# The scores of two heads by two matmuls on 64 partitions each, with the queries unpadded in one buffer

### What does this kernel compute?

```python
def gqa_blocks(q, k, v):
    b, s, _, d = q.shape                      # s = 4096, d = 64
    nq = s // Q_BLOCK
    scale = d ** -0.5
    qb = q.reshape(b, nq, Q_BLOCK, N_KV_HEADS, Q_PER_KV, d).transpose(1, 0, 2, 3, 4, 5)

    def attend(q_blk):
        sc = jnp.einsum('bqkgd,bskd->bkgqs', q_blk, k).astype(jnp.float32) * scale
        p = jax.nn.softmax(sc, axis=-1).astype(v.dtype)
        return jnp.einsum('bkgqs,bskd->bqkgd', p, v)
...
        q = apply_axial_rope(rmsnorm(q.reshape(b, s, N_Q_HEADS, HEAD_DIM), q_norm[l]), cos, sin)
        k = apply_axial_rope(rmsnorm(k.reshape(b, s, N_KV_HEADS, HEAD_DIM), k_norm[l]), cos, sin)
```

### What was edited?

Both query heads of a pair are written by one instruction into `AT[:, c, :]`, one on each half of the partitions. The two zero fills and the use of `vn` for queries go. Each score matmul reads 64 partitions of `KT` and of `AT` instead of 128. The number of matmuls, their 512 columns, their PSUM banks and all waits stay.

```diff
-                e.memset(AT[64:128, 0:4, :], 0.0)
-                e.memset(vn[0:64, :, :], 0.0)
                 for c in range(4):
                     rope_mul(("q", tb, c), ("q", tb, c), 56, t)
-                    e.tensor_tensor(out=AT[0:64, c, :], in0=mxf[0][0:64, :], in1=mxf[2][0:64, :], op=ALU.mult)
-                    e.tensor_tensor(out=vn[64:128, c, :], in0=mxf[0][64:128, :], in1=mxf[2][64:128, :], op=ALU.mult
+                    e.tensor_tensor(out=AT[:, c, :], in0=mxf[0], in1=mxf[2], op=ALU.mult
                                     ).then_inc(s["qb"], T.up("qb", tb, c))
...
                             p = free("qk", tb, hp, kb)
-                            e.matmul(p[:, 0, :], lhsT=KT[:, kb * 128:(kb + 1) * 128], rhs=AT[:, hp, :],
+                            e.matmul(p[:, 0, :], lhsT=KT[0:64, kb * 128:(kb + 1) * 128], rhs=AT[0:64, hp, :],
                                      start=True, stop=True)
-                            e.matmul(p[:, 1, :], lhsT=KT[:, kb * 128:(kb + 1) * 128], rhs=vn[:, hp, :],
+                            e.matmul(p[:, 1, :], lhsT=KT[64:128, kb * 128:(kb + 1) * 128], rhs=AT[64:128, hp, :],
                                      start=True, stop=True).then_inc(s["qk"], T.up("qk", tb, hp, kb))
```

### Where does the old version spend its time?

The page is one execution under the profiler, slowest core; times in us unless marked ns, Lnnn a source line. Parts: engine busy times, 40 slices in busy tenths (PEclk is TensorE's granted clock), DMA queues, the critical chain, the costliest instruction groups (busy, mean ns, idle before and its releaser), DMA issues.

```text
span 3237.8 us, 33567 instructions; the slowest of 8 cores (3218.2 to 3237.8 us)
## 1 busy us (share of the span) xinstructions
PE 2577.4 (80%) x11832; PEld 1114.0 (34%) x11832; DVE 1052.9 (33%) x1306; ACT 1079.9 (33%) x1575; POOL 311.0 (10%) x365
## 2 busy tenths in 40 slices
PE   1979797979788887479769779869679769678878
PEld 1434343434333443223224323324223334222333
DVE  2141414232333324331431431532431532422432
ACT  1121212122221212259121359221369222378221
POOL 1202010111101020000011000011000011000110
PEclk7989898989898998789889889989889989889989
DMA  9949494958778695710469410569310579310684
GB/s 181 141 96 135 90 135 97 136 99 110 99 98 107 94 115 99 118 23 7 72 91 140 91 30 7 83 89 138 78 30 11 84 94 135 59 30 10 103 100 71
DMA packets 376209, 285.46 MB, mean 88 GB/s; under 512 B 7920, under 2 KB 354160, under 8 KB 376048
## 3 DMA queue, kind: packets, MB, share of 16 engines
q0 software_dynamic: 357552, 227.69, 54.4%
q1 hardware_dynamic: 18496, 55.62, 5.3%
HBM read 489.98 MB, written 16.78 MB: 157 GB/s over the span
## 4 chain that ended last, share of the span: by engine, by line
PE 54%; DMA 13%; DVE 11%; ACT 11%; issue 9%; another core or an unknown queue 2%; POOL 1%; ACTq 0%; DVEq 0%; SPq 0%; POOLq 0%
PE pa L806 23%; PE pb L818 14%; ACT mx L549 7%; DMA wun<-wu 6%; DMA wun<-w_pr 3%; PE pa L907 2%; DVE hT L598 2%; PE pb L961 2%; PE pa L961 2%; PE pa L792 2%; DVE sg L736 1%; DVE mx L622 1%; PE pa L858 1%; PE pb L929 1%
## 5 line engine op out<-in xcount | busy, mean ns | idle before, releaser
L806 PE MATMUL pa<-hT,wun 128*128 128x512 bf16 x4224 | 945.7, 386 | 68.0 <-DMA wun<-wu 43.7
L806 PEld LDWEIGHTS pa<-hT,wun 128*128 128x128 bf16 x4224 | 415.5, 99 | 595.4 <-issue 125.4
L818 PE MATMUL pb<-wd,AT 128*128 128x512 bf16 x2112 | 461.3, 379 | 20.9 <-DVE AT L606 20.9
L606 DVE TENSOR_TENSOR AT<-sg,pa 128x512 bf16<-128x512 f32 x264 | 181.6, 688 | 833.8 <-ACT sg L476 833.8
L476 ACT ACTIVATE sg<-pa 128x512 f32<-128x512 f32 x264 | 157.7, 597 | 728.2 <-PE pa L806 728.1
L549 ACT ACTIVATE mx<-pa 128x1024 bf16<-128x1024 f32 x352 | 367.6, 1174 | 19.9 <-PE pa L921 19.7
L818 PEld LDWEIGHTS pb<-wd,AT 128*128 128x128 bf16 x2112 | 204.9, 98 | 267.6 <-issue 26.5
L410 POOL DMA_DIRECT2D wun<-wg x132 | 116.5, 883 | 1305.6 <-PE pa L806 764.7
L792 PE MATMUL pa<-ident,htok 128*128 128x128 bf16 x784 | 77.7, 259 | 198.3 <-DVE htok L592 140.0
L929 PE MATMUL pb<-mx,VA 128*128 128x512 bf16 x512 | 195.8, 382 | 21.9 <-ACT mx L549 21.9
L931 PE MATMUL pb<-mx,VB 128*128 128x512 bf16 x512 | 196.1, 383 | 0.0
(11 more groups left out here) (123 smaller groups left out, 2255.1 us busy)
## 6 DMA issues: line engine op xcount, KB each, us to landing
wun<-wg POOLq DMA_DIRECT2D x132, 512.0 KB, 9.7
wun<-wu POOLq DMA_DIRECT2D x132, 512.0 KB, 11.9
wun<-w_bg POOLq DMA_DIRECT2D x24, 1024.0 KB, 9.3
xr<-xin SPq DMA_DIRECT2D x32, 512.0 KB, 3.5
wun<-w_pr POOLq DMA_DIRECT2D x24, 512.0 KB, 10.8
wd<-wd POOLq DMA_DIRECT2D x4, 2816.0 KB, 50.4
wun<-w_kkv POOLq DMA_DIRECT2D x8, 1024.0 KB, 13.2
x1s<-xr SPq DMA_DIRECT2D x16, 512.0 KB, 2.7
```

The lines of the kernel that those rows point to most:

```text
L606: e.tensor_tensor(out=AT[:, j, :], in0=sg[j % 2][:, :], in1=p[:, 1, :], op=ALU.mult).then_inc(s["at"], T.up("at", t, j))
L806: i = e.matmul(p[:, a, :], lhsT=weights(key, 8)[:, k, c * 128:(c + 1) * 128], rhs=hT[:, k, :], start=(k == 0), stop=(k == 7))
L818: i = e.matmul(p[:, a, :], lhsT=AT[:, j, b * 128:(b + 1) * 128], rhs=wd[:, j, a * 512:(a + 1) * 512], start=(j == 0), stop=(j == NJ - 1))
```

### How fast was the old version?

| | |
|---|---|
| time, median of 3 runs | 3247.97 us (3241.34 to 3257.19) |
| the profiled execution | 3239.33 us, span 3237.8 us on the slowest core |
| PE busy | 2577.4 us (80%) |
| ACT busy | 1079.9 us (33%) |
| DVE busy | 1052.9 us (33%) |
| exponentials, L549 on `pa` and `pb` | 367.6 + 187.7 us, 512 of them |
| granted PE clock, mean by core | 0.906 to 0.908 of full speed |
| chain that ended last | PE 54%, DMA 13%, DVE 11%, ACT 11%, issue 9% |

### What happened to the run time?

The edit hardly moved the run time (-0.34%).

| | before | after |
|---|---|---|
| time, median of 13 runs each | 3246.48 us | 3237.03 us |
| ratio of after to before | | 0.9966 (95% interval 0.9955 to 0.9978) |
| profiled execution | 3239.33 us | 3233.96 us |
| PE busy | 2577.4 us | 2545.3 us |
| DVE busy | 1052.9 us | 1028.1 us |

The ratio times 3246.48 us is 11 us less (7 to 15 us). The medians count every run; the ratio leaves out runs in which one half of the chip was slower than the other. The busy time of TensorE can't be compared to the microsecond: the page before lists 11832 matmuls, the page after 11603 of as many, for instance 4133 of the 4224 of the feed-forwards' line.

The account below looks back on a forecast made before the run. ScalarE was taken to bound attention at full clock, 0.90 us per exponential. Savings of about 3.4 us and 3 us from scores and 5.5 us from the write, summed as 5 to 12 us, gave 3239 us, range 3215 to 3285 us.

Parts of the forecast that it names:

- the write: Ahead of the exponentials: one query write of about 0.69 us replaces two, on the path 8 times, saving some 5.5 us.
- the scores: Score matmuls in attention: faster pairs save about 3.4 us at head-pair starts and say 3 us at the slow clock.
- ScalarE sets the pace of attention: Attention at full clock: ScalarE needs 0.90 us per exponential, 512 times, more than TensorE's 0.86 us per key block.
- TensorE would need 0.65 us per key block instead of 0.86: Attention's key blocks: two score matmuls side by side take some 0.22 us instead of 0.43, so TensorE needs 0.65 us.
- the large saving that ScalarE was to hide: TensorE's drop from 0.86 to 0.65 us per key block, claimed off the path because ScalarE still wants 0.90 us.
- the starts of the pairs of heads: At 16 starts ScalarE sat idle 1.32 us; score pairs faster by 0.21 us save about 3.4 us in all.
- the slow clock: Start of each tile, where ScalarE waits for scores: a few microseconds more saved, say 3 us.
- the zero fills were off the path: VectorE's query preparation: removing the fills gains nothing, since behind them it waited 2.61 us for ScalarE anyway.
- The feared fall of the clock: Inside attention: less busy TensorE is granted half clock, 1.28 us a block, costing about 97 us over half the blocks.
- The prediction's way to the other side: Half clock inside attention for half of 512 blocks, time near 3340 us; chance of slower by over 0.5% was 0.20.

### Why was the prediction right, with one step that was wrong?

The forecast was 3239 us, a gain of 5 to 12 us and most likely no change beyond 0.5%; measured were 3237.03 us and a ratio of 0.9966 (0.9955 to 0.9978), 11 us. The range, 3215 to 3285 us, would have held without any gain as well, so it is the terms of the sum that have to be judged: the write 5.5 us expected and 5.5 us measured, the scores 3.4 + 3 us expected and 3.4 us measured in all.

**Main cause.** The change takes time off where ScalarE waits, and leaves the pace of attention alone. Writing a pair of queries in one instruction of 0.69 us instead of two took 5.5 us off (199.5 to 194.0 us from the first query matmul to the first exponential, four tiles), and the scores took 3.4 us off the stretch of the exponentials (488.2 to 484.8 us). With the single write alone the ratio was 0.9984 (0.9969 to 0.9998) and the first stretch 193.3 us; with the 64-partition matmuls alone it was 1.000 (0.9988 to 1.0013), the first stretch 199.3 us and the exponentials 486.4 us. The write is thus the larger part. The two parts make 8.9 us in the traces; the other 2 us of the measured 11 are within its interval and have no cause shown.

**That ScalarE sets the pace of attention was right.** An exponential of 128x1024 starts every 0.90 us in both kernels (1999.02 to 2001.73 us before, 1911.50 to 1914.21 us after, three each), and its record grows from one to the next as it falls behind. ScalarE's busy time did not change (1079.9 and 1080.2 us). With half of its work left out (only one head of each pair gets its exponential), the stretch of the exponentials of the kernel before fell from 488.2 to 455.3 us, and TensorE's steps add up to 0.87 us a block.

**That TensorE would need 0.65 us per key block instead of 0.86 was wrong.** The prediction took the two matmuls of a pair to run side by side in 0.22 us and counted a step of 0.43 us saved by half. They do start within 0.01 us of each other (at the full clock nearly all of 3878 recorded pairs of the 8 cores are 3 to 4 ns apart), and two such pairs in a row are 0.22 us apart. But each pair stands between value matmuls on 128 partitions. At both changes the weight load is recorded at the new matmul itself and not during the one ahead: the step was 0.31 us into the pair and 0.32 to 0.33 us out of it, against 0.21 to 0.22 us between matmuls of one height. Two extra 0.1 us eat the 0.215 us that the pair saves: 0.86 us a block after, 0.87 us before. This is shown by attention without ScalarE's limit: with half of the exponentials left out of both kernels, their stretches were 455.3 and 451.4 us, where 0.2 us on each of 512 blocks would have been over 100 us; with two pairs in a row, and so half as many changes, it was 401.2 us. The error hardly shows in the time, because ScalarE needs 0.90 us a block whether TensorE needs 0.86 or 0.65. That part of the right number is luck: the large saving that ScalarE was to hide did not exist.

The page "TensorE: Matmul & The Clock Gate" of the Trainium skill (Part 3, "The mechanism") says that matmuls on different row groups run concurrently, started some 4 ns apart, and the trace agrees: 3 to 4 ns at the full clock here. In the same place it says that a weight load overlaps a running matmul only where the row groups differ. That fits the two changes of height, where old and new tiles share rows; but in the kernel before, loads for the same rows are in the shadow of the matmul that runs. For the second score matmul this is so in all 4096 blocks of the 8 cores, as here, where its own matmul starts at 1952.23 us:

```profile
1952.01 0.38 PE L919 MATMUL pa<-AT,KT 128*128 128x512 bf16 x1
1952.02 0.10 PEld L921 LDWEIGHTS pa<-vn,KT 128*128 128x128 bf16 x1
```

So here it is the change of height, and not shared rows alone, that costs.

**What the scores gave was half of what the sum had.** Expected were 3.4 us at the starts of the pairs of heads, 16 times 0.21 us, and 3 us at the slow clock. Measured were 3.4 us in all, in two parts. At the three changes of pair in a tile, ScalarE's idle time fell by 0.10 us only (1.32 to 1.22 us, mean of 96 changes), in 12 places 1.2 us. Here too the pair saved 0.21 us and the change of height took half of it back: the pair starts 0.31 us after the value matmul ahead of it, where the second of the two score matmuls started 0.43 us after it before. The rest is in the first pair of a tile. From the first exponential of a tile to the first of its second pair it went from 32.45 to 31.87 us, 0.58 us, of which 0.10 us is the change of pair itself; the other 0.48 us, four times, make 1.9 us. At the half clock a block took 1.71 us before and 1.51 us after.

This second part depends on when the clock becomes full. In the kernel before, the first pair took 32.0 us in tiles where that was 4.8 us after the first exponential and 33.1 us where it was 7.0 to 7.2 us; with the 64-partition matmuls alone it took 31.6 and 32.5 us, 0.4 to 0.6 us less at the same moment. In that run the clock was late (over 6.5 us) in 21 of 32 tiles, against 15 before; with the whole change it was full within 6.3 us in all 32. That is most of the difference between the 1.8 us that the matmuls gave alone and the 3.4 us of the whole change: 31.87 against 32.19 us, four times 0.32 or 1.3 us. What moved the clock was not separated.

**The write was sized right.** 8 times 0.69 us were expected, 5.5 us, and 5.5 us were measured with the whole change, 6.2 us with the write alone (199.5 to 193.3 us). The two places of a tile are seen in ScalarE's rows: 9.14 to 8.45 us between the last two square roots, 7.10 to 6.41 us of wait ahead of the exponentials.

**That the zero fills were off the path was right.** With the two fills put back into the kernel after, the ratio was 0.9951 (0.9933 to 0.9969) and the stretch ahead of the exponentials 193.5 us.

**The feared fall of the clock did not come.** The prediction's way to the other side was a half clock inside attention, near 3340 us. But the granted clock there stayed full. The windows of the kernel after (busy times of PE, PEld, DVE, ACT and POOL, then the clock):

```profile
1894.00:1901.00 7.00, 5.25 (x16) 0.85 (x16) 0.00 (x0) 6.00 (x7) 0.00 (x0) 0.52 0.00 0
1901.00:1924.00 23.00, 22.59 (x102) 5.67 (x104) 0.00 (x0) 22.95 (x26) 0.00 (x0) 1.00 0.00 1
1929.00:1952.00 23.00, 22.52 (x100) 5.56 (x100) 4.73 (x3) 23.00 (x26) 0.00 (x0) 1.00 0.04 10
```

After the 7 us at 0.52 with which the tile begins, it is 1.00. On all 8 cores and in all four tiles it was full from 8 us after the first exponential to the last one, and the mean from the first to the last was 0.977 in both kernels. TensorE did not come down to 0.65 us a block in this change, though, so what the clock does at that load was not put to the test; with the order grouped and half of the exponentials left out, at 0.755 us a block, it was full there as well.

### What carries over to other kernels?

Before a saving on one engine is counted, read the starts of the next engine in the chain: here records that grow while the starts keep their distance of 0.90 us marked the engine that was behind. Then measure the saving itself with that engine out of the way. Two matmuls on 64 partitions each do run as one, but alternated with matmuls on 128 partitions they lost it again at the two changes of height (0.87 us a block before, 0.86 us after). Two pairs in a row gave 50 us once half of ScalarE's work was left out; in the kernel with all exponentials the grouped order was not run. And look for what the operand's layout costs elsewhere: the second write of 0.69 us on a serial path was worth more here than the scores' matmuls.

### What did the runs show of the hardware that was not expected?

A change between matmuls on 64 and on 128 partitions put about 0.1 us more between starts at the full clock (0.31 to 0.33 instead of 0.215 us), in both directions, about the length of the weight load itself (0.09 to 0.10 us), and 0.1 us at the half clock as well (a block took 1.51 us, where three steps of 0.43 us would be 1.29 us: 0.11 us more at each of two changes). Between two successive pairs on 64 partitions there was no such cost (0.22 us). Whether the load itself takes that time or something else in the change does was not separated. One matmul on 64 partitions has a record as long as one on 128 (396 and 388 ns in the mean).
